# First two modulation quarters loaded, summed and turned ahead of x in a two-layer diffusion trunk

**Profile.** One profiled execution on the slowest core, in us unless ns is written; L12 is line 12 of the kernel. 1 busy time (PEld: TensorE's weight loads), 2 busy tenths in 40 slices (PEclk: granted clock), 3 DMA queues, 4 the chain that ended last, 5 costly groups with the idle time before them and its releaser, 6 DMA issues.

```text
span 984.7 us, 11410 instructions
## 1 busy us (share of the span) xinstructions
PE 957.7 (97%) x4769; PEld 787.9 (80%) x4769; DVE 531.3 (54%) x598; ACT 334.5 (34%) x436; POOL 32.8 (3%) x68
## 2 busy tenths in 40 slices
PE   6878999999999999999999999999999999999997
PEld 4647888888888888889888888898888888888886
DVE  5685375454455456687666645756455424433444
ACT  6544351232133223353322224543134113412432
POOL 1000200010001000000101000000000000000000
PEclk9798999999999999999999999999999999999999
DMA  9976453444345334504765431253433232223201
GB/s 312 352 266 227 134 192 133 172 150 150 130 154 189 133 109 172 189 19 154 237 197 198 176 123 44 86 193 128 160 117 107 86 118 97 86 87 124 89 22 64
DMA packets 80554, 144.64 MB, mean 147 GB/s; under 512 B 3918, under 2 KB 33714, under 8 KB 80504
## 3 DMA queue, kind: packets, MB, share of 16 engines
q1 hardware_dynamic: 78244, 139.48, 41.6%
q0 software_dynamic: 2128, 4.40, 1.3%
q10 hardware_dynamic: 132, 0.04, 0.0%
HBM read 141.78 MB, written 2.13 MB: 146 GB/s over the span
## 4 chain that ended last, share of the span: by engine, by line
PE 93%; DVE 2%; DMA 1%; SPq 1%; issue 1%; ACT 1%; DVEq 0%
PE ps L400 30%; PE ps L402 30%; PE ps L401 30%; PE ps L599 1%; DMA ada_raw<-in_ada_w_dram 1%; PE ps L511 1%; PE ps L676 1%; SPq L324 0%; SPq L342 0%; PE ps L429 0%; PE ps L614 0%; DVE xs L1354 0%; DVE y L1138 0%; DVE y L1103 0%; DVE in_lo L1149 0%
## 5 line engine op out<-in xcount | busy, mean ns | idle before, releaser
L1068 DVE TENSOR_TENSOR w_parts<-raw,w_parts 128x2048 fp32r<-128x2048 f32 x81 | 185.6, 2292 | 259.9 <-ACT w_parts L818 259.8
L400 PE MATMUL ps<-in_hi,w_parts 128*128 128x512 f32 (+1 forms) x784 | 290.8, 371 | 0.9 <-DVE in_lo L1149 0.5
L401 PE MATMUL ps<-in_lo,w_parts 128*128 128x512 f32 (+1 forms) x784 | 288.6, 368 | 0.0
L402 PE MATMUL ps<-in_hi,w_parts 128*128 128x512 f32 (+1 forms) x784 | 288.6, 368 | 0.0
L818 ACT ACTIVATE w_parts<-raw 128x2048 fp32r<-128x2048 f32 x81 | 154.7, 1911 | 389.1 <-PE ps L402 388.4
L400 PE MATMUL ps<-w_parts,mid_hi 128*128 128x512 f32 x576 | 224.4, 390 | 0.0
L402 PE MATMUL ps<-w_parts,mid_lo 128*128 128x512 f32 x576 | 224.1, 389 | 0.0
L401 PE MATMUL ps<-w_parts,mid_hi 128*128 128x512 f32 x576 | 224.1, 389 | 0.0
L400 PEld LDWEIGHTS ps<-in_hi,w_parts 128*128 128x128 f32 x784 | 148.4, 189 | 29.4 <-issue 3.7
L402 PEld LDWEIGHTS ps<-in_hi,w_parts 128*128 128x128 f32 x784 | 148.3, 189 | 24.3
L401 PEld LDWEIGHTS ps<-in_lo,w_parts 128*128 128x128 f32 x784 | 148.4, 189 | 24.1
(11 more groups left out here) (147 smaller groups left out, 461.1 us busy)
## 6 DMA issues: line engine op xcount, KB each, us to landing
raw<-in_ffn_w_dram SPq DMA_DIRECT2D x64, 1024.0 KB, 5.1
ada_raw<-in_ada_w_dram SPq DMA_DIRECT2D x56, 512.0 KB, 5.6
raw<-in_conv_in_w_dram SPq DMA_DIRECT2D x16, 512.0 KB, 5.0
ada_raw<-in_ada_w_dram SPq DMA_DIRECT2D x5, 1024.0 KB, 10.6
ada_sum<-in_ada_w_dram SPq DMA_DIRECT2D x5, 1024.0 KB, 7.9
raw<-in_ada_w_dram SPq DMA_DIRECT2D x4, 1024.0 KB, 11.0
mod_rows<-in_ada_w_dram SPq DMA_DIRECT2D x4, 1024.0 KB, 11.2
raw<-in_conv_in_w_dram SPq DMA_DIRECT2D x4, 1024.0 KB, 5.5
```

The costliest lines, as they stand in the source:

```text
L400: nc.tensor.matmul(o, hi, b_hi, start=start, stop=False)
L401: nc.tensor.matmul(o, hi, b_lo, start=False, stop=False)
L402: return nc.tensor.matmul(o, lo, b_hi, start=False, stop=stop)
L1068: nc.vector.tensor_tensor(w_lo[:, u % W_SLOTS, :], raw[:, u % RAW_SLOTS, :], w_hi[:, u % W_SLOTS, :].bitcast(F32), ALU.subtract).then_inc( ...
```

**Old kernel.**

| | us |
|---|---|
| median of 3 runs | 985.09 |
| lowest to highest | 984.95 to 986.08 |
| the profiled execution, its own time | 986.65 |
| its span in the trace | 984.7 |
| TensorE matmuls busy | 957.7 (97% of the span) |
| VectorE busy | 531.3 (54%) |
| ScalarE busy | 334.5 (34%) |

**Computes.**

```python
# D_MODEL = 1024, SEQ = 512, DEPTH = 2: layer 0 mixes by pooling, layer 1 by a short convolution
def rms_norm(x, g):
    return x * rsqrt(mean(x * x, axis=-1) + 1e-6) * g

def modulate(h, shift, scale):
    return h * (1.0 + scale) + shift

for i in range(DEPTH):
    sh_m, sc_m, gt_m, sh_f, sc_f, gt_f = split(silu(c) @ ada_w[i] + ada_b[i], 6)
    h = modulate(rms_norm(x, norm_g[i, 0]), sh_m, sc_m)
    y = pool_mixer(h, pool_w, pool_scale) if i == 0 else short_conv_mixer(h, conv_in_w, conv_w, conv_out_w)
    x = x + gt_m * rms_norm(y, norm_g[i, 1])
    hf = modulate(rms_norm(x, norm_g[i, 2]), sh_f, sc_f)
    x = x + gt_f * rms_norm(square(relu(hf @ ffn_w1[i])) @ ffn_w2[i], norm_g[i, 3])

def pool_mixer(h, w_grp, scale):      # groups of 256 features, windows of 2, 4, 8, 16 tokens
    # d_g = mean of h over the window around each token, minus h
    # y_g = d_g @ w_grp[g]
    return y * scale
```

**Change tried.** SyncE queues the first two pieces of the modulation ahead of the four tiles of x. TensorE sums both and turns them ahead of the first transposition of x; ScalarE copies the vector rows and the first sums ahead of the squares; VectorE builds the selection columns and does `columns(0)` ahead of `norm_x`, which is now four calls in a row. No instruction is added or removed.

```diff
--- before.py
+++ after.py
@@ -310,9 +310,6 @@
             sp.dma_start(c_col[:, :], c.rearrange("l (p k) -> p (l k)", k=NC)).then_inc(c_in, 16)
             sp.dma_start(pool_row[0:1, :], pool_scale[0:1, :]).then_inc(row_in, 16)
             sp.dma_start(gate_row[0:1, :], ada_b[0:1, GATE_M * D:(GATE_M + 1) * D]).then_inc(row_in, 16)
-            for j in range(NT):
-                sp.dma_start(xs[:, j, :], x[0, j * P:(j + 1) * P, :]).then_inc(x_in[j], 16)
-
             def load_pre(i):
                 before = [b for b in range(i) if PRE_SLOTS[b] == PRE_SLOTS[i]]
                 if before:
@@ -371,6 +368,8 @@
 
             for i in range(2):
                 load_pre(i)
+            for j in range(NT):
+                sp.dma_start(xs[:, j, :], x[0, j * P:(j + 1) * P, :]).then_inc(x_in[j], 16)
             load(POOL_U)
             for i in range(2, PRE_F - 1):
                 load_pre(i)
@@ -746,16 +745,17 @@
             pe.wait_ge(ident_ready, 1)
             pe.wait_ge(vec_in, 16 * 5)
             nc.tensor.transpose(ps[:, ADA_BANK, 0:V_END], vec_rows, ident[0:V_END, 0:V_END]).then_inc(vec_turned, 1)
+            pe.wait_ge(silu_ready, 2)
+            pe.wait_ge(vec_ready, 1)
+            add_up(0)
+            add_up(1)
+            pe.wait_ge(picks_step, 3)
+            turn_up(0)
             turn_x(0)
             turn_x(1)
             turn_x(2)
-            pe.wait_ge(silu_ready, 2)
-            pe.wait_ge(vec_ready, 1)
-            add_up(0)
             turn_x(3)
-            add_up(1)
             window(4)
-            turn_up(0)
             window(5)
             add_up(2)
             add_up(3)
@@ -933,10 +933,11 @@
                     act.wait_ge(ada_turned, n - 1)
                 nc.scalar.activation(ada_rows_sb[:, n % 2, 0:Q], ps[:, sums_bank(n), 0:Q], ACT.Copy).then_inc(ada_row, 1)
 
+            act.wait_ge(vec_turned, 1)
+            nc.scalar.activation(vec[:, :], ps[:, ADA_BANK, 0:V_END], ACT.Copy).then_inc(vec_ready, 1)
+            copy_sums(0)
             first_squares(0)
             first_squares(1)
-            act.wait_ge(vec_turned, 1)
-            nc.scalar.activation(vec[:, :], ps[:, ADA_BANK, 0:V_END], ACT.Copy).then_inc(vec_ready, 1)
             first_squares(2)
             copy_x(0)
             first_squares(3)
@@ -985,7 +986,6 @@
                 part = first_part(*FIRST_MADE[i]) if i < 4 else (slice(None), slice(2 * FIRST_MADE[i], 2 * FIRST_MADE[i] + 2))
                 nc.scalar.activation(in_hi[part], xt[part], ACT.Copy).then_inc(f_hi, 1)
 
-            copy_sums(0)
             split_hi(POOL_U)
             pool_input(0)
             pool_input(1)
@@ -1259,18 +1259,14 @@
                         op = nc.vector.tensor_scalar(bands[:, 1 + e, i, c:c + 1], bands[:, 0, i, c:c + 1], w / count, None, ALU.mult)
             op.then_inc(ends_ready, 1)
             row_on_all(0, pool_row[:, :])
-            norm_x(0)
-            norm_x(1)
 
             dve.wait_ge(ident_ready, 1)
             nc.vector.tensor_tensor(pick_two[:, :], ident[:, 0:32:16], ident[:, 32:64:16], ALU.add).then_inc(picks_step, 1)
-            norm_x(2)
             for i in (2, 3):
                 dve.wait_ge(picks_step, i - 1)
                 nc.vector.tensor_tensor(pick_two[:, :], pick_two[:, :], ident[:, 32 * i:32 * (i + 1):16], ALU.add).then_inc(picks_step, 1)
             dve.wait_ge(picks_step, 3)
             nc.vector.tensor_copy(picks[:, :], pick_two[:, 0:1].to_broadcast([P, P])).then_inc(picks_step, 1)
-            norm_x(3)
 
             def two_tokens():
                 dve.wait_ge(pads_ready, 1)
@@ -1381,9 +1377,11 @@
                 part = first_part(*FIRST_MADE[i]) if i < 4 else (slice(None), slice(2 * FIRST_MADE[i], 2 * FIRST_MADE[i] + 2))
                 nc.vector.tensor_tensor(in_lo[part], xt[part], in_hi[part].bitcast(F32), ALU.subtract).then_inc(f_lo, 1)
 
+            columns(0)
+            for j in range(NT):
+                norm_x(j)
             two_tokens()
             four_tokens()
-            columns(0)
             split_lo(POOL_U)
             diff(0)
             diff(1)
```

**Outcome.** Run time stayed within half a per cent, up by 0.49%.

The changed kernel takes 990.16 us (median of 15 runs, 988.1 to 992.38), the kernel before 984.95 us (15 runs, 984.01 to 988.0). The medians lie 5.2 us apart. The ratio, over all runs of both, is 1.0049 with a 95% interval of 1.0039 to 1.0059, which makes it 4.8 us: slower, and clear of the noise. The profiled execution took 990.67 us and its span is 989.0 us, 4.3 us above the span before.

A forecast was written before the change was run, and what follows sets the result against it. The start was taken as bound by transfers, then a chain through TensorE. The group starting about 2.5 us later, less 0.2 us for faster sums, gave 985.1 + 2.3 = 987.4 us, range 984.3 to 989.3.

The forecast's parts named there:

- the early modulation columns: On VectorE: the early column step takes about 0.6 us out of its work; still earlier columns buy nothing more.
- the landing of the first tile of x: In the queue behind two megabytes: 2.1 MB at 0.35 MB per us, landing near 11 us instead of before 5.18.
- the predicted 22.1: On ScalarE: the last copy of x ends near 22.1 us instead of 18.02, 4.1 us late.
- the pace of the norm: On ScalarE: 2.7 us for the first tile, 1.4 for each of three more, 1.05 for each of four copies.
- the predicted 2.3: At the end of the kernel: the delay carried through, less 0.2 us for faster sums, 985.1 + 2.3 = 987.4 us.
- The slack of 1.5 us: Before the first pool group: the last in_lo write ended at 27.87 and the group started at 29.4 us.
- the order just before the group: in_lo ready near 31.4 us, the second pair's sums turned near 31.5, the group starting about 2.5 us later.
- The clock: TensorE's clock never falls, the group takes about 2.9 us, not 5.4, ending at 985.1 us; doubted; chance of same 0.36.
- nothing behind the group absorbs the delay: Behind the first pool group: TensorE then VectorE in order, without transfer waits, so the delay carries to the end.

**Why the prediction was right in direction and wrong in size.**

The main cause of the 5.2 us: x stands behind two modulation pieces in the queue, so the norm of x begins 9 us later, at 14.23 us instead of 5.18, and the first pool group, which had 1.5 us of slack to x, has to wait for it. Putting x behind the two pieces in the queue, with nothing else changed, cost 4.7 us (ratio 1.0049, the same as the whole change).

- The prediction said that the kernel would be slower because x moves behind two megabytes, while the early modulation columns take only 0.6 us out of VectorE's work. Right: the last `in_lo` write, which the group needs, ended at 34.94 instead of 27.87. The columns were finished at 16.1 instead of 22.8 and had to wait for x; from the last copy of x to the last `in_lo` VectorE took 9.3 us instead of 9.9.
- It put the landing of the first tile of x, and with it the start of the norm, near 11 us. **This is the step that failed:** the norm began at 14.23. The larger part is the landing itself, which the prediction worked out as the bytes of the two pieces over the full rate (2.1 MB at 0.35 MB per us). The tile landed at 13.2 us in the changed kernel, 2.2 later; over the four traces with this order of the queue it landed between 12.3 and 13.2. Two things are seen to go with it. The rate was lower at first, 165 GB/s between 3 and 4 us and 302 in the next, where the kernel before had 311 and 348. And what follows in the queue travelled along: 3.03 MB had arrived by 12 us, 0.9 more than the two pieces, and no tile of x was complete.
- The smaller part of the same step is that it let ScalarE begin the norm at that landing. The new order on ScalarE has the copy of the first sums ahead of the first squares, and those sums need the second modulation piece, which TensorE could sum only from 11.95, in 1.94 us. ScalarE was idle from 8.62 to 13.95 for them and squared x at 14.23, 1.1 us behind the landing. So of the 3.5 us by which the end of the last copy of x (25.61) missed the predicted 22.1, 2.2 are the landing, 1.1 this wait, and 0.3 the pace of the norm itself (11.4 us instead of 11.1). The landing is enough for the miss: with the queue order alone, where ScalarE waited for x only, the kernel lost 4.7 us and not the predicted 2.3. Taking the wait away, with the squares of two tiles ahead of the sums' copy, won nothing (991.0 us), as VectorE then held x back instead (below). The wait shows alone when x goes first and the new engine order is kept: the norm then began at 18.46 with x long there, and the kernel took 10.2 us more than before.
- The pace of the norm was read rightly, 2.7 us for the first tile with its table load. With that load moved to where ScalarE idled, the norm took 10.4 us instead of 11.4, so 1.0 of the 1.28 us was won; the ratio was 1.0040, which the noise does not tell from 1.0049. The Trainium skill, "ScalarE activation tables: per-element evaluation and per-set limits", section "What a function is on this engine", puts functions of two different sets one table load of 1283 ns apart; this trace agrees, with 1.28 us for each.
- The slack of 1.5 us was right: 7.1 us of late `in_lo` became 5.6 at the start of the group (29.47 to 35.08). So was the order just before the group, where the turned sums of the second pair come last, 0.1 us behind `in_lo`. But the prediction's own times, with these sums turned near 31.5, put the group 2.0 us late, and it added up 2.5.
- The clock was named as the way to end not slower, and 0.2 us was allowed for it. TensorE's granted clock stayed at 1.00 over 24 to 35 us, where the kernel before had 0.5 to 0.76. TensorE then idled for 3.8 us ahead of the turning, as the prediction feared, and the clock dropped inside the group: its products take 0.28 us each up to the one at 35.75 and 0.42 from 36.04. The group took 4.54 us instead of 5.40. That is 0.9 us back, too little against 5.6.
- That nothing behind the group absorbs the delay was right for this pair of traces: 4.5 us at the last group's output and at the first FFN transpositions, 4.3 us at the end of the span.

The two halves of the change don't add: the engine order alone costs 10.2 us, the queue order alone 4.7, both 5.2. Once the engines serve the modulation first, the queue order that brings it first is the better one; but the norm of x then starts only near 14 us, and it is the longer path.

An instruction that waits holds all that stands behind it on its engine. The Trainium skill, "Perfetto Trace Analysis", section "Tensor Engine Instruction (MATMUL, LD_WEIGHTS)", calls ScalarE, VectorE and GpSimd strict FIFO. The traces agree: with the squares of two tiles ahead of the sums' copy, x was squared at its landing, at 12.33 us, but VectorE, which had the modulation columns next, held the scaling until 18.62, 1.4 us later than in the changed kernel.

**What to carry to other kernels.**

When two inputs share a saturated queue, find which of them heads the longer chain of work after its landing, and let that one go first: here x had 11 us of ScalarE and 10 us of VectorE behind it, the modulation only 4.2 us, from the sums of its second piece (11.95) to its finished columns (16.13). Before moving an instruction forward on an engine, ask what it waits for, because all behind it inherits that wait; the neighbour's new start follows from the later of the two inputs. Do not take a landing in a shared queue from the bytes ahead alone: here that gave 11 us, and 12.3 to 13.2 were measured. And when one instruction is moved past another, follow every engine of the pair, as an early result is held back by the next engine that has something else first in its order.

**What was not expected of the hardware.**

Where the granted clock fell differed between near variants, and the cost depended on what ran there. The first pool group, the same 24 products, took 5.40, 5.39, 4.54, 4.53, 4.29 and 3.04 us in the six traces (both kernels and four variants of them). With the squares of two tiles moved ahead of the sums' copy, the clock was at 0.50 from 28 to 32 us, over window products that nothing waited for, and the group ran at the full level. These are single executions; the times of one kernel alone spread over 4.3 us (the changed one) and 4.0 us (the one before) in 15 runs each.

A transfer at the head of the queue did not reach the full rate at once: the modulation pieces, read in rows of 1 KB, moved at 165 GB/s between 3 and 4 us, where x, in rows of 4 KB, had moved at 311. These are the windows of 1 us of the kernel before and of the changed one (stretch, length, busy time of each engine, granted clock, share of the DMA engines, GB/s):

```profile
3.00:4.00 1.00, 0.73 (x1) 0.49 (x2) 0.00 (x0) 1.00 (x1) 1.00 (x6) 1.00 0.92 311
4.00:5.00 1.00, 1.00 (x2) 0.33 (x1) 0.43 (x2) 0.48 (x2) 0.72 (x1) 1.00 0.95 348
```

```profile
3.00:4.00 1.00, 0.74 (x1) 0.49 (x2) 0.00 (x0) 0.82 (x1) 1.00 (x6) 1.00 0.58 165
4.00:5.00 1.00, 1.00 (x2) 0.33 (x1) 0.26 (x2) 0.67 (x2) 0.72 (x1) 1.00 0.91 302
```

Both stood at the head of the queue and were issued at 1.9 us. Whether the row length makes the difference was not tried.
